# Three gate quarters of the first token group move from the ends of three tiles into the last tile

## The edit

The last step of `QUARTERS_0` (index 17) loses its quarter, in each of tiles 0 to 2, and `QUARTERS_E` has one more at the steps 1, 9 and 11, which were empty. Step 1 stands between the delta scores and the transposes of `X`; steps 9 and 11 stand, in the levels 3 and 4 of the triangular solve, between the product into `PT` and the product that reads the copy of it. A tile of 0 to 2 now has 11 quarters and tile 3 has 14, and the sum stays 68. All engines read the same tuples.

```diff
-QUARTERS_0 = (1, 1, 1, 0, 1, 1, 1, 1, 0, 1, 1, 0, 1, 0, 1, 0, 0, 1)
-QUARTERS_E = (1, 0, 1, 1, 1, 0, 1, 1, 1, 0, 1, 0, 1, 0, 1, 0, 1, 0)
+QUARTERS_0 = (1, 1, 1, 0, 1, 1, 1, 1, 0, 1, 1, 0, 1, 0, 1, 0, 0, 0)
+QUARTERS_E = (1, 1, 1, 1, 1, 0, 1, 1, 1, 1, 1, 1, 1, 0, 1, 0, 1, 0)
```

## The computation

```python
def _layer(h, pos, k_past, v_past, s0, conv_past, w, prompt):
    xn = _rms_norm(h, norm_mix)
    qa, ka, va, qkv_b, z, a, b, gate_logits = jnp.split(xn @ w_in, split_idx, axis=-1)
    ...
    oa = _swa_prompt(qa, ka, va, sinks)
    ...
    s_new, ob = _delta_prompt(s0, qb, kb, vb, g, beta)
    ob = _gated_rms_norm(ob, z, gdn_norm)
    ga, gb = jnp.split(jax.nn.sigmoid(gate_logits), 2, axis=-1)
    h = h + (ga * (oa @ w_oa) + gb * (ob @ w_ob)) @ w_out
    hn = _rms_norm(h, norm_ffn)
    return h + (jax.nn.silu(hn @ w_gate) * (hn @ w_up)) @ w_down

def _gated_delta_chunk(S, q, k, v, g, beta):
    ...
    u = lax.linalg.triangular_solve(a_mat, rhs, left_side=True, lower=True, unit_diagonal=True)
    o = eg[..., None] * jnp.einsum('bhid,bhde->bhie', q, S) + jnp.einsum('bhij,bhje->bhie', qk, u)
    S_new = jnp.exp(gc[..., -1])[..., None, None] * S + jnp.einsum('bhjd,bhj,bhje->bhde', k, w_last, u)
    return S_new, o
```

## The kernel as it stood

| what | value |
|---|---|
| three runs | 3271.38, 3276.99, 3283.56 us; median 3276.99 us |
| profiled execution | 3272.14 us, span 3270.4 us, mean granted clock 0.994 |
| TensorE busy over the span | 3218.8 us (98%) |
| VectorE, ScalarE busy | 1873.9 us (57%), 1420.3 us (43%) |
| TensorE busy, 331 to 341 us (end of tile 0, start of tile 1) | 9.65 of 10 us, granted clock 1.00 |
| TensorE busy, 381 to 391 us (end of tile 2, start of tile 3) | 8.05 of 10 us, granted clock 0.98 |
| TensorE busy, 391 to 430 us (rest of tile 3) | 36.34 of 39 us, granted clock 0.92 |
| granted clock, 391 to 396 us and 411 to 416 us | 0.70 and 0.66 |

### Its profile

One profiled execution on the slowest core, in us unless ns is written; L12 is line 12 of the kernel. 1 busy time (PEld: TensorE's weight loads), 2 busy tenths in 40 slices (PEclk: granted clock), 3 DMA queues, 4 the chain that ended last, 5 costly groups with the idle time before them and its releaser, 6 DMA issues. The chain is left out here.

```text
span 3270.4 us, 58839 instructions
## 1 busy us (share of the span) xinstructions
PE 3218.8 (98%) x23436; PEld 2816.3 (86%) x23436; DVE 1873.9 (57%) x3644; ACT 1420.3 (43%) x3060; POOL 416.9 (13%) x511
## 2 busy tenths in 40 slices
PE   9999999999999999999999999999999999999998
PEld 8877799999998777898988777899998877889896
DVE  6735555544446543784756543686665744578484
ACT  5424443222234444463643543454453443446362
POOL 3211200423402111000002021000001212000000
PEclk9989999999999999999999999999999999999999
DMA  5533233746645323354554323345564422345452
GB/s 215 199 124 110 96 109 113 258 168 232 233 149 170 111 85 117 116 177 126 177 181 152 129 91 116 111 149 155 150 206 134 155 93 92 112 136 182 122 181 94
DMA packets 165872, 476.36 MB, mean 146 GB/s; under 512 B 20864, under 2 KB 22864, under 8 KB 162128
## 3 DMA queue, kind: packets, MB, share of 16 engines
q1 hardware_dynamic: 165600, 472.59, 43.7%
HBM read 404.28 MB, written 69.24 MB: 145 GB/s over the span
## 5 line engine op out<-in xcount | busy, mean ns | idle before, releaser
L674 DVE TENSOR_TENSOR wl<-raw,wh 128x512 fp32r<-128x512 f32 (+1 forms) x699 | 628.5, 908 | 492.0 <-ACT wh L665 489.2
L665 ACT CAST wh<-raw 128x512 fp32r<-128x512 f32 (+1 forms) x699 | 535.6, 776 | 448.4 <-PE bank L955 367.7
L955 PE MATMUL bank<-xnT,wh 128*128 128x512 f32 (+2 forms) x2432 | 719.7, 379 | 8.8 <-ACT gate L1743 5.8
L955 PE MATMUL bank<-hnT,wh 128*128 128x256 f32 (+2 forms) x3016 | 580.6, 290 | 3.4 <-ACT V L2048 3.4
L955 PEld LDWEIGHTS bank<-xnT,wh 128*128 128x128 f32 x2432 | 425.2, 190 | 82.6 <-issue 18.0
L955 PEld LDWEIGHTS bank<-hnT,wh 128*128 128x128 f32 x3016 | 473.6, 188 | 8.8 <-ACT V L2048 4.2
L955 PE MATMUL bank<-hid,wh 128*128 128x512 f32 (+1 forms) x1760 | 467.5, 353 | 0.0
L955 PE MATMUL bank<-xnT,wl 128*128 128x512 f32 (+2 forms) x1280 | 458.8, 362 | 0.0
L955 PE MATMUL bank<-hnT,wl 128*128 128x256 f32 (+2 forms) x1508 | 437.2, 290 | 0.0
L955 PE MATMUL bank<-Tm,wh 128*128 128x256 f32 x2016 | 368.6, 282 | 0.4 <-ACT sg L2048 0.4
L955 PEld LDWEIGHTS bank<-hid,wh 128*128 128x128 f32 x1760 | 309.5, 188 | 45.8
(11 more groups left out here) (384 smaller groups left out, 4474.9 us busy)
## 6 DMA issues: line engine op xcount, KB each, us to landing
raw<-in_wstream SPq DMA_DIRECT2D x250, 512.0 KB, 3.6
raw<-wsum SPq DMA_DIRECT2D x252, 256.0 KB, 3.4
wh<-split SPq DMA_DIRECT2D x96, 512.0 KB, 3.6
wl<-split SPq DMA_DIRECT2D x96, 512.0 KB, 4.5
raw<-in_wstream SPq DMA_DIRECT2D x189, 256.0 KB, 2.7
ops_in<-in_wstream SPq DMA_DIRECT2D x44, 512.0 KB, 7.7
wsum<-ops_out SPq DMA_DIRECT2D x22, 1024.0 KB, 6.3
split<-wh SPq DMA_DIRECT2D x32, 512.0 KB, 2.7
```

What stands on the lines that cost most here:

```text
L665: act.copy(hi_cell(n), raw_cell(n)).then_inc(sem("hi_done"), 1)
L674: nc.vector.tensor_tensor(lo_cell(n), raw_cell(n), hi_cell(n).bitcast(F32), ALU.subtract).then_inc(sem("lo_done"), 1)
L955: ins = nc.tensor.matmul(*a, **k)
```

## Expected

TensorE was taken to bound the stretch, its work unchanged; 1.6 us added less 0.3 us saved, with clock gains (2.7 us) and losses (up to 3.9 us) taken to cancel, gave +1 us: 3278 us, range 3270 to 3286 us.

## Measured

The kernel needs nearly the same time, 0.31% more.

The changed kernel takes 3289.39 us (median of 22 runs, 3275.78 to 3300.06) against 3280.23 us for the kernel before (22 runs, 3268.29 to 3284.75): a ratio of 1.0031 with a 95% interval of 1.0022 to 1.0041, that is some 10 us slower (0.0031 x 3280).

A forecast was written before the change was run, and what follows sets the result against it.

The forecast's parts named there:

- the old places: Last step of tiles 0 to 2: each emptied end turns some 1.4 us of work into idle; three may save 0.3 us.
- the new ones: Three filled steps of the last tile: about 4.5 us of quarters against 3.24 us of waits, some 1.6 us added.
- the clock there: Last tile's two clock drops gone: 2.7 us back; clock lowered at tile ends instead: up to 3.9 us lost; taken to cancel.
- strongest way to end slower: All three tile ends lose the clock and gate results meet busy banks: 1.3 + 3.9 and some 3 us, about 3285 us.

## Looking back

### Why the prediction was wrong

It forecast 3278 us, 1 us above the median of three runs that it had; the changed kernel takes 3289.39 us against 3280.23 us for the kernel before, both over 22 runs, and is slower by 0.31% (0.22 to 0.41%), 9.2 us. Of the 11.4 us between forecast and result 3.2 us are the base, 3276.99 us in the three runs and 3280.23 us in the 22; some 8 us are the change's. That the time stays within 0.5%, to which it gave 0.95, held.

**The main cause is that the quarters are taken from a fixed sequence.** A quarter is a piece of a gate projection, put between the steps of the delta chain as filler; four quarters make a block, and ScalarE reads a block out when its fourth quarter is done. Two quarters taken out of the first two prompt tiles shift every block behind them, so that in the third prompt tile, to which no quarter was added, blocks end at steps 0, 5 and 10 of its 18 instead of 2, 7 and 14. At step 0 the block's narrow products wait 1.53 us for a bank that still holds the decay rows; at step 10 ScalarE, which ran its work in program order, reads the block out ahead of the attention's exponentials, and TensorE waits 2.17 us for those. Behind both waits TensorE runs near half clock: the granted clock is 0.57 from 341 to 349 us and 0.53 from 377 to 383 us. That tile takes 58.44 us instead of 49.82 us, 8.62 of the 9.14 us by which the three tiles behind the emptied ends grew. TensorE is idle 4.75 us longer in it (58.44 less 51.91 us of work, before 49.82 less 48.04 us) and, with a quarter less to run, busy 3.87 us longer. With the block ends at steps 0 and 10 of that tile put off by one step, and all else of the change kept, the kernel took 3280.76 us, 0.06% (-0.07 to 0.20%) above the kernel before. With tile ends and last tile as before, but two quarters moved from the second prompt tile into the third so that blocks end there at steps 0 and 10, it was 0.28% (0.15 to 0.42%) slower; the wait at step 0 came back in it, and the one at step 10 did not, since one of the moved quarters covered it.

**The step that failed** is the one that treated three moved quarters as three pieces of work with an old place and a new one. It summed the old places (0.3 us saved), the new ones (+1.6 us) and the clock there (2.7 us given back, up to 3.9 us lost, taken to cancel), and put nothing into its +1 us for the order of the blocks. The tile between the old and the new places was not looked at; it measured +8.62 us. The clock was charged to the wrong places as well: it stayed at 1.00 behind the emptied tile ends as such, and fell behind the slid block ends. The prediction named the order of the blocks only in its strongest way to end slower, as "gate results, now complete at other steps, meet busy banks", with some 3 us beside 3.9 us of lost clock at the tile ends. That this case came to about 8 us more, near the 9.2 us measured, is in good part luck: the 3.9 us were not lost at the tile ends, and the order of the blocks cost near three times its 3 us.

**The tile ends were read rightly.** The prediction said that the quarter there covers a wait of its own length, and that without it the key transposes, the next tile's first work on TensorE, start no earlier. At the end of the second prompt tile they start 2.66 us behind the state products, before 2.72 us, after a wait of 1.37 us. With the ends emptied and the block order kept, the kernel took 3281.61 us against 3280.02 us, 0.09% (-0.03 to 0.21%): a cost there is not clear of noise, at most some 7 us by the interval, and in its profile the granted clock stayed at 1.00 behind all three such waits.

**The last tile was read nearly rightly.** Three quarters of about 1.5 us were expected to disappear for the most part in waits of 1.86, 0.83 and 0.55 us and in a clock that no longer falls; the forecast there was +1.6 us less 2.7 us. From the emptied end ahead of it to its own last state update, with three quarters more in its steps, the tile took 45.15 us instead of 44.56 us, and its clock was 1.00 instead of 0.92. The sum left out that a block end moves into this tile too: it has three instead of two, each with 16 narrow products that take some 1.8 us together. These are the rows, in the timeline of TensorE of the changed kernel, of the three places that had been idle:

```profile
402.32 0.68 PE L1342 MATMUL bank<-cm,X 64*64 64x64 f32 x16
...
421.13 0.46 PE L1394 MATMUL bank<-PT,X 64*64 64x64 f32 x16
...
427.55 0.46 PE L1394 MATMUL bank<-PT,X 64*64 64x64 f32 x16
```

None has idle time ahead of it any more; what the filled waits and the clock gave paid for the added work to within 0.59 us, and nothing was left over against the 8.62 us of the tile ahead.

**The clock** fell in the third prompt tile after waits of 1.37 and 1.53 us, and again after one of 2.17 us: a pair of wide matmuls took 1.22 us instead of 0.73 us, the level of 1.2 GHz instead of 2.4 GHz. Each of these places so cost more than its idle time. The Trainium skill, "TensorE: Matmul & The Clock Gate", Part 1, says that the throttled clock is the default state and that activity releases it. The trace agrees in that these two drops stand behind waits; at the emptied ends of the first and the third prompt tile, where a wait of 1.37 us stands without another close behind it, the clock stayed at 1.00.

**ScalarE** stood idle for 3.76 us before the unfinished block at step 10, although the exponentials behind it had their inputs from 371.1 us on, 3.5 us before the block was complete. The Trainium skill, "TensorE: Matmul & The Clock Gate", "Architectural detail: the array is 16× 32×32, not 1× 128×128", says that ScalarE's queue is strictly first in, first out; the trace agrees with these 3.76 us.

**What stays open.** How the loss divides between the two block ends. With the one at step 10 alone put off the median was 3284.15 us and the tile 4.1 us shorter. With the one at step 0 alone put off the median was 3284.86 us while the profiled tile was only 0.35 us shorter, because a wait of 1.48 us for the copy of the keys took the place of the bank's. With both put off the tile took 52.31 us, 2.0 us less than with step 10 alone. So in the profiles the end at step 10 is worth 4.1 to 5.8 us and putting off the one at step 0 gave 0.4 to 2.0 us.

Single profiles cannot divide it more finely, since the clock falls differently in executions of the same steps. In the second prompt tile the changed kernel waits 0.58 us for the readout of the block that now ends at step 9. Behind that wait the clock fell in the changed kernel (first row) and stayed up in the run with both block ends of the next tile put off (second row), which has the same steps there:

```profile
317.72 1.12 PE L955 MATMUL bank<-xnT,wh 128*128 128x512 f32 x2 [0.58 <-ACT gate L1743]
```

```profile
320.10 0.70 PE L956 MATMUL bank<-xnT,wh 128*128 128x512 f32 x2 [0.58 <-ACT gate L1744]
```

The tile took 49.81 us in the one and 48.32 us in the other; two more runs with the same steps there have 49.81 and 48.33 us. In the two runs with the shorter time the clock had fallen just ahead of the tile, where the last stretch to the first landmark took 6.1 us instead of 4.6 us. Why it fell at the one place or the other is open. In the run with slid block ends and filled tile ends some 5 of the 10.2 us lie in the two tiles that were edited; whether the other 5 us are more than noise is open as well, as the interval reaches down to 5 us.

### What to carry to other kernels

Where filler work is dealt out from a running sequence, moving one piece renumbers all that follow it: list, for old and new, at which step every unit is complete and who must read it out, before any waits are summed. If the count per tile is a multiple of the unit, the pattern repeats and one tile tells of all; a change that breaks the multiple has to be read tile by tile. On an engine that takes its work in program order, as ScalarE did here, the readout of a filler belongs behind the work that the critical chain waits for.

### What the runs showed of the hardware that was not expected

An emptied stretch of 1.37 us at a tile's end left the granted clock at 1.00 where quarters followed, while the same wait with one of 1.48 or 1.53 us closely behind it came ahead of a drop to half clock; and with the first wait filled, a wait of 1.51 us at the bank came ahead of one too (granted clock 0.83 from 340 to 350 us). Longer and shorter waits did both. In the last tile of the run with emptied ends and kept block order, a wait of 1.48 us left the clock up (0.73 us for the pair of wide matmuls behind it), where the kernel before had one of 1.86 us and a drop in the same place (1.17 us). And behind the same wait of 0.58 us at the same step of the second prompt tile such a pair took 1.12 and 0.97 us in two executions and 0.70 us in two others. The length of one wait does not tell whether the clock falls, so the cost of a small wait in such a chain is uncertain by one or two microseconds in any one execution.

The spread between executions lies almost wholly ahead of the first landmark. In the seven profiled executions, one of each kernel here, that landmark stands between 282.38 and 297.48 us, though all run the same steps up to it, and what follows the last tile's landmark takes 2843.8 to 2845.7 us in all of them. Spans of single profiles therefore compare badly here, and tiles set against each other by a landmark compare well.
